# The sample's eight tokens leave the head of the input projection: packed product behind block 0, parked in DRAM, finished in the first gather phase

### Which function is being tuned?

```
xn   = rmsnorm(x)
proj = xn @ w_in                    # 1024 x 2472: q_nope, q_pe, ckv, kpe, fq, fk, fv, f_logit
       per-head rmsnorm, rope, ckv = rmsnorm(ckv); k_nope, v = split(ckv @ w_ukv)
o    = [MLA attention (8 heads) | forgetting attention (8 heads)]   # sample: also over its paged cache
h    = x + groupnorm(o) @ w_o
q    = rmsnorm(h) @ w_peer_q        # 8 heads x 2 x 128
       top 16 of 128 sub-keys twice, top 16 of 256 sums -> 128 experts and gates for each token
y    = h + sum_k gate_k * gelu(u[expert_k] . rmsnorm(h)) * v[expert_k]
also returned: the new ckv, kpe, fk, fv and logf rows of prompt and sample
```

### What was edited?

The order becomes blocks 0 to 3, then the sample. Block 0's input is loaded first and its projection runs while `w_in` arrives; block 1 is normalised and turned during it. The sample's input is turned early into an own tile, `xsT`, and multiplied once behind block 0, in four column groups of TensorE beside each other (32 products of 512 and 32 of 106 columns); the raw result is copied from PSUM and stored to DRAM. When 40 tokens of block 0's v gathers are done, it is loaded again into places of the ring that are taken out of it for the rest of that phase; its norms, keys and rows are made there, with its two TensorE steps at tokens 64 and 72. Block 0's keys are expanded behind the first column group of block 1, and its heads are turned in two halves within block 1. The sample's expert numbers are turned at token 101 (before: 110), its u and v rows follow at tokens 110 and 119 (before: 112 and 120).

```diff
+SAMPLE_PLACES, SAMPLE_PLACES_END = [160, 164, 176, 180, 64, 68, 72], 40
-S_U, S_V = 112, 120
+EXPERTS_S_AT, S_U, S_V = 101, 110, 119
...
-        ORDER = [SBLK] + list(range(NB))
+        ORDER = list(range(NB)) + [SBLK]
+        XROWS = [P, BD] + [P] * (NB - 1)
+
+        def projected(t, i, w=512):
+
+            if t == NB:
+                return raw[0:BD, 512 * i:512 * i + w]
+            return ps[0:P, i, 0:w]
...
+            if q == P + SAMPLE_PLACES_END:
+                queue = [e for e in queue if e[0] not in SAMPLE_PLACES]
...
         @block.sync
         def _(sp):
+            sp.dma_start(x_first, x_prompt[0:P, :]).then_inc(x_first_in, 16)
             sp.dma_start(con[:, :], consts).then_inc(const_in, 16)
-            sp.dma_start(gs[:, :], gains.partition_broadcast(P)).then_inc(const_in, 16)
             sp.dma_start(gT[:, :], g_cols).then_inc(const_in, 16)
             sp.dma_start(hb[0:BD, :], x_sample).then_inc(x_in, 16)
-            sp.dma_start(x_first, x_prompt[0:P, :]).then_inc(x_first_in, 16)
+            sp.dma_start(gs[:, :], gains.partition_broadcast(P)).then_inc(const_in, 16)
...
             load_x(2)
+            sp.wait_ge(s_staged, 1)
+            for j in range(4):
+                sp.dma_start(raw_dram[:, 512 * j:512 * j + 512], stage[32 * j:32 * j + BD, 0:512]).then_inc(raw_out, 16)
+                w = TAIL // 4
+                sp.dma_start(raw_dram[:, 2048 + w * j:2048 + w * j + w],
+                             stage[32 * j:32 * j + BD, 512:512 + w]).then_inc(raw_out, 16)
+            load_x(3)
             store_rows(0)
-            load_x(3)
+            load_x(4)
...
+            sp.wait_ge(raw_out, 128)
+            sp.wait_ge(top_done, 2)
+            sp.wait_ge(v_used, SAMPLE_PLACES_END)
+            sp.dma_start(raw[0:BD, :], raw_dram).then_inc(raw_in, 16)
+            sp.dma_start(wkS, w_k).then_inc(raw_in, 16)
+            store_rows(NB)
+
             sp.wait_ge(sc_done, 4 * NB)
+            sp.wait_ge(s_rows, 64)
             sp.dma_start(dcon, dec_consts).then_inc(dec_in, 16)
...
+            def stage_sample():
+                act.wait_ge(s_proj, 1)
+                for j in range(4):
+                    rows = slice(32 * j, 32 * j + BD)
+                    nc.scalar.activation(stage[rows, 0:512], ps[rows, 5, :], ACT.Copy)
+                    last = nc.scalar.activation(stage[rows, 512:512 + TAIL // 4], ps[rows, 6, 0:TAIL // 4], ACT.Copy)
+                last.then_inc(s_staged, 1)
...
             gate_exp(1)
+            tail_group_norms(NB)
+            copy_rotated(NB)
+            query_squares(NB)
+            copy_latents(NB)
+            head_norms(NB)
+            act.wait_ge(rows_out, 80 * (NB + 1))
+            act.wait_ge(s_rows, 64)
             route_copies(2)
...
             top_experts(1)
             open_gates(1)
+            tail_and_keys(NB)
+            queries_and_keys(NB)
             u_phase(1, {8: [lambda: add_y(0)], 30: [lambda: copy_idxT(1)], 38: [lambda: finish_gates(1)],
...
             turn_x(0)
             pe.wait_ge(xnT_done, 1)
-            for c in range(DC):
+            for c in range(DC - 2):
                 pe.wait_ge(win_in[c], 16)
                 for i in PROJ_ORDER:
                     project_in(0, i, c)
-                if c == 3:
+                if c == 1:
                     turn_x(1)
-            pe.wait_ge(xnT_done, 2)
-            pe.wait_ge(fv_done, 1)
+                if c == 5:
+                    turn_x(2)
+            for i in PROJ_ORDER:
+                for c in (DC - 2, DC - 1):
+                    pe.wait_ge(win_in[c], 16)
+                    project_in(0, i, c)
+            pe.wait_ge(xnT_done, 3)
             for c in range(DC):
-                project_in(1, 3, c)
+                for j in range(4):
+                    T_.matmul(ps[32 * j:32 * j + BD, 5, :], xsT[:, BD * c:BD * c + BD], win[:, c, 512 * j:512 * j + 512],
+                              start=(c == 0), stop=(c == DC - 1), tile_position=(0, 32 * j), skip_group_check=True)
+                w = TAIL // 4
+                for j in range(4):
+                    last = T_.matmul(ps[32 * j:32 * j + BD, 6, 0:w], xsT[:, BD * c:BD * c + BD],
+                                     win[:, c, 2048 + w * j:2048 + w * j + w], start=(c == 0), stop=(c == DC - 1),
+                                     tile_position=(0, 32 * j), skip_group_check=True)
+            last.then_inc(s_proj, 1)
             turn_latents_in(0)
...
+            for t in (1, 2):
                 pe.wait_ge(fv_done, t)
                 for c in range(DC):
                     project_in(t, 3, c)
+                if t == 1:
+                    sum_decays(0)
+                    pe.wait_ge(const2_in, 16 * 4)
+                    pe.wait_ge(s_staged, 1)
+                    expand_latents(0)
                 pe.wait_ge(tail_read, t)
...
-            v_phase(0)
+            v_phase(0, {64: lambda: turn_latents_in(NB), 72: lambda: expand_latents(NB)})
...
-                      S_U - 2: turn_experts_s}
+                      EXPERTS_S_AT: turn_experts_s}
```

More of the change, by code:

```diff
@@ L128, in build @@
         x_first = part(48, D)
-        Vs = part(66, 512)
-        sq = [part(72, 2048)] * NB + [part(157.25, 2048)]
+        stage = part(64, 512 + TAIL // 4)
+        sq = [part(72, 2048)] * (NB - 1) + [part(157.25, 2048), part(64, 2048)]
+        raw = part(160, WIN)
+        wkS = part(72, 512)
+        pe9s = [pe9] * NB + [part(169.75, 288).rearrange("p (h d) -> p h d", h=9)]
+        rp9s = [rp9] * NB + [part(170.875, 288).rearrange("p (h d) -> p h d", h=9)]
+        rts = [rt] * NB + [part(172, 288).rearrange("p (i h d) -> p i h d", i=2, h=9)]
+        Qks = [Qk] * NB + [part(173.25, QW)]
+        Kks = [Kk] * NB + [part(178.375, QW)]
         wo_ch = [part(80 + 4 * c, D) if c < 4 else part(128 + 4 * (c - 4), D) for c in range(DC)]
@@ L195, in build @@
         QKB = [7, 5, 6, 7, 5, 6, 7, 5]
-        KVB = [5, 5, 5, 5, 2]
+        KVB = [5, 5, 5, 2, 5]
         OPB = [5, 6, 6, 6]
@@ L236, in build @@
         mrep = sb("mrep", [P, 256])
+        xsT = sb("xsT", [P, DC * BD])
         ptab = sb("ptab", [1, BD * NPG], I32)
@@ L283, in build @@
         proj_ps = sem("proj_ps")
+        raw_out = wo_late_in
+        raw_in = const_in
         sq_done = sem("sq_done")
@@ L360, in build @@
         s_sum = sem("s_sum")
+        s_staged = s_sum
         s_op = sem("s_op")
@@ L365, in build @@
         s_q = sem("s_q")
+        s_proj = s_q
         s_qr = sem("s_qr")
@@ L478, in store_rows @@
                         else [lat_s, kpe_s, fk_s, fv_s, lf_s])
-                fv = V[:, b, 512:1024] if b < NB else Vs[0:n, :]
-                sp.wait_ge(fv_done, t + 1)
+                fv = V[:, b, 512:1024] if b < NB else projected(t, 3)
+                if b < NB:
+                    sp.wait_ge(fv_done, t + 1)
                 sp.wait_ge(qk_done, t + 1)
                 sp.dma_start(outs[0], ckvn[0:n, :]).then_inc(rows_out, 16)
-                sp.dma_start(outs[1], rp9[0:n, 8, :]).then_inc(rows_out, 16)
-                kf = Kk[0:n, H * KM:].rearrange("p (h d) -> p h d", h=H)
+                sp.dma_start(outs[1], rp9s[t][0:n, 8, :]).then_inc(rows_out, 16)
+                kf = Kks[t][0:n, H * KM:].rearrange("p (h d) -> p h d", h=H)
                 sp.dma_start(outs[2].rearrange("t (h d) -> t h d", h=H), kf[:, :, 0:FD]).then_inc(rows_out, 16)
@@ L522, in _ @@
             load_wq_quarter(3)
-            store_rows(4)
+            store_rows(NB - 1)
             sp.wait_ge(sc_ps, 4)
@@ L633, in free_place @@
                 elif before == "queries_s":
-                    pool.wait_ge(s_q, 1)
+                    pool.wait_ge(s_q, 2)
                 else:
@@ L718, in x_squares @@
             def x_squares(t):
-                m = ROWS[ORDER[t]]
-                if t == 1:
+                m = XROWS[t]
+                if t == 0:
                     act.wait_ge(x_first_in, 16)
                 else:
[L724 to L727, removed]
+                    act.wait_ge(x_in, 16 * t)
+                if t > 2:
+                    act.wait_ge(proj_ps, 5 * (t - 2))
+                junk = xn_flat[(1, 0, 0, 1, 0)[t]]
+                nc.scalar.activation(junk[0:m, :], x_of[t][0:m, :], ACT.Square,
                                      accum_out=ssa[0:m, 0:1]).then_inc(sumsq, 1)
@@ L733, in tail_group_norms @@
                 n = ROWS[b]
[L734 to L740, removed]
+                if b < NB:
+                    act.wait_ge(proj_ps, 5 * t + (5 if t == NB - 1 else 1))
+                    nc.scalar.activation(V[0:n, b, 512:1024], projected(t, 3), ACT.Copy).then_inc(fv_done, 1)
+                    act.wait_ge(proj_ps, 5 * t + (5 if t == NB - 1 else 2))
+                else:
+                    act.wait_ge(raw_in, 48 + 32)
+                nc.scalar.activation(sq[t][0:n, 1024:1536], projected(t, 2), ACT.Square)
+                if b < NB:
```

(130 more changed lines are left out.)

57 lines of the change are left out of this document (20 added, 37 removed).

### What did one profiled run look like?

How to read it: one execution, slowest core, us unless ns; L and a number is a source line. 1 busy time by engine, 2 the same in 40 slices (tenths; PEclk the granted TensorE clock), 3 DMA queues, 4 the chain that set the end, 5 groups by cost and what they waited for, 6 DMA issues and landing times.

```text
span 2240.4 us, 31659 instructions
## 1 busy us (share of the span) xinstructions
PE 1682.7 (75%) x11199; PEld 707.8 (32%) x11199; DVE 1121.7 (50%) x2717; ACT 384.0 (17%) x812; POOL 1218.3 (54%) x1076
## 2 busy tenths in 40 slices
PE   8999888795789687789999777787666323236896
PEld 2455766440113343433334333331111000001221
DVE  2544798889305776391006676771000455552272
ACT  1222253311001122311213222310000000000110
POOL 0000074667777688466668787666233544454765
PEclk9999997888999888899999888899788655557997
DMA  5005395899999999999999999999999999999998
GB/s 230 23 21 181 118 372 205 313 408 407 393 409 378 381 377 399 379 353 395 399 399 391 397 399 399 399 367 391 402 401 401 409 404 404 404 405 393 410 385 310
DMA packets 258554, 784.77 MB, mean 350 GB/s; under 512 B 36593, under 2 KB 45450, under 8 KB 254938
## 3 DMA queue, kind: packets, MB, share of 16 engines
q0 software_dynamic: 150784, 547.43, 62.8%
q1 hardware_dynamic: 106442, 231.08, 27.6%
q10 hardware_dynamic: 1168, 4.23, 0.5%
HBM read 775.80 MB, written 6.81 MB: 349 GB/s over the span
## 4 chain that ended last, share of the span: by engine, by line
DMA 36%; PE 27%; POOL 16%; issue 7%; DVE 7%; SPq 7%; ACT 1%; DVEq 0%; POOLq 0%; ACTq 0%
POOL arena L650 15%; DMA arena<-peer_v,idxT 15%; DMA arena<-peer_u,eidx 14%; PE ps L1726 7%; PE ps L2039 6%; DMA arena<-vn_pool 5%; DVE arena L1488 3%; PE ps L2101 3%; PE ps L1966 2%; SPq L564 2%; SPq L567 2%; SPq L562 2%; PE ps L1955 1%; POOL arena L661 1%; PE ps L1841 1%
## 5 line engine op out<-in xcount | busy, mean ns | idle before, releaser
L650 POOL DMA_INDIRECT arena<-peer_u,eidx x512 | 642.9, 1256 | 626.7 <-PE ps L1955 275.1
L1488 DVE CUSTOM_DVE_ANT_0 arena<-arena 128x1024 f32<-128x1024 f32 x512 | 619.6, 1223 | 679.2 <-DMA arena<-peer_u,eidx 676.9
L650 POOL DMA_INDIRECT arena<-peer_v,idxT x512 | 521.6, 1019 | 359.8 <-PE ps L2039 252.6
L2039 PE MATMUL ps<-arena 128*32 128x512 f32 x2048 | 545.6, 638 | 100.7 <-DMA arena<-peer_v,idxT 97.8
L2101 PE MATMUL ps<-arena 128*128 128x512 f32 x512 | 291.0, 696 | 79.5 <-DMA arena<-kpe_pool 77.5
L2170 PE MATMUL ps<-arena 128*32 128x512 f32 x512 | 105.5, 895 | 264.3 <-DMA arena<-vn_pool 263.9
L990 ACT ACTIVATE arena<-ps 128x512 f32<-128x512 f32 x256 | 152.8, 597 | 519.8 <-PE ps L2101 519.7
L2039 PEld LDWEIGHTS ps<-arena 128*32 128x32 f32 x2048 | 104.1, 113 | 414.6 <-DMA arena<-peer_v,idxT 334.3
L1726 PE MATMUL ps<-arena 128*128 128x512 f32 (+3 forms) x400 | 172.7, 586 | 0.8 <-DMA arena<-w_in 0.8
L2101 PEld LDWEIGHTS ps<-arena 128*128 128x128 f32 x512 | 95.7, 207 | 204.0 <-issue 115.6
L2170 PEld LDWEIGHTS ps<-arena 128*32 128x32 f32 x512 | 13.3, 128 | 295.0 <-DMA arena<-vn_pool 148.2
(11 more groups left out here) (316 smaller groups left out, 1529.4 us busy)
## 6 DMA issues: line engine op xcount, KB each, us to landing
arena<-kt_pool SPq DMA_DIRECT2D x256, 320.0 KB
arena<-vn_pool SPq DMA_DIRECT2D x256, 320.0 KB
arena<-w_q SPq DMA_DIRECT2D x16, 1024.0 KB, 20.8
arena<-w_in SPq DMA_DIRECT2D x8, 1236.0 KB, 11.5
arena<-w_o SPq DMA_DIRECT2D x16, 512.0 KB, 10.6
arena<-w_q SPq DMA_DIRECT2D x4, 2048.0 KB, 11.0
arena<-peer_u,eidx POOLq DMA_INDIRECT x512
arena<-peer_v,idxT POOLq DMA_INDIRECT x512, 9.4
```

The costliest lines, as they stand in the source:

```text
L650: pool.indirect_dma_start(place[PLACE[q]], None, table, bass.IndirectOffsetOnAxis(ap=index, axis=0)).then_inc(g[SIGNAL[q]], 16)
L1488: V_.tensor_tensor_reduce(rows, rows, x, 1.0, 0.0, ALU.mult, ALU.add, acc[:, k:k + 1]).then_inc(u_used, 1)
L2039: return T_.matmul(ps[32 * j:32 * j + 32, i, :], W32[:, j, c, :], place[PLACE[q]][:, 512 * i:512 * i + 512], start=(c == 0), stop=(c == 31 ...
```

### How fast was the old version?

| what | us |
|---|---|
| median of 3 runs | 2242.89 (2238.61 to 2243.33) |
| profiled execution | 2242.21, span 2240.4 |
| PE busy | 1682.7 (75% of the span) |
| VectorE busy | 1121.7 (50%) |
| ScalarE busy | 384.0 (17%) |
| GpSimd busy | 1218.3 (54%) |
| moved by DMA | 784.77 MB, mean 350 GB/s |

### Did it help?

New time over old: 0.9924, so faster.

The kernel takes 2226.32 us (median, 2222.65 to 2229.66); before it is 2243.11 us beside it. Ratio 0.9924, 95% interval 0.9908 to 0.9940: 17.0 us faster (13.5 to 20.6). The profiled execution took 2229.66 us, its span is 2227.9 us.

A forecast was written before the change was run, and what follows sets the result against it. It took TensorE, not the weights' load, to bound the kernel up to about 276 us, and full DMA engines from 400 us on. -21 - 2 + 1 + 1 = -21 us gave 2222 us, between 2211 and 2236.

The forecast's parts named there:

- the second: At the kernel's end, turning the sample's expert numbers nine tokens earlier saves perhaps 2 us.
- 2 to take off: Two costs of 1 us each: hardly changed bytes (0.4 MB), and fewer gather places for 88 tokens.
- the first term: In the head, block 1 starts near 64 us instead of 85.64, about 21 us earlier, and the gathers with it.
- That the head is bound by TensorE and block 0 can take the sample's place there: Head: TensorE busy 45.00 of 45.00 us; block 0 starts at about 11 us and ends near 48.
- That the packed sample takes 15 us: Behind block 0: the sample's product in four column groups takes 12.8 + 2.6 = 15 us, at 0.40 each.
- That block 0's expansion and heads stand late enough in block 1 for block 0's vector work: In block 1: block 0's expansion and heads come late enough for its vector work; no size given.
- That a shift of the start arrives whole at the end: DMA engines stay full from 400 us on, so an earlier start of gathers moves the end by the same amount.
- That turning the sample's numbers earlier saves 2 us: At the end GpSimd waits for the sample's expert numbers at 2184.62 us; turning them nine tokens earlier saves perhaps 2 us.
- That fewer gather places cost 1 us: In the gather phase, fewer gather places for 88 tokens may cost 1 us.
- the strongest way to the other side: Gather phase: TensorE waits for the reloaded sample, twelve places run dry, front saves only 8 us: 2250 us; slower 0.08.

### Why the prediction held in its time and erred in its terms

The main cause of the 17.0 us is two gains that add up. The earlier start of the expert gathers, because the sample's 40 products no longer stand ahead of block 0, is worth 10.8 us: so much was left when only the end was set back to the old one. The earlier turning of the sample's expert numbers is worth 8.1 us: so much the kernel before gained from those three constants alone. The forecast had 21 for the first, 2 for the second, and 2 to take off. That its sum came within 4 us of the measured gain is in part luck: the first term was about twice too large, the second four times too small.

*That the head is bound by TensorE and block 0 can take the sample's place there:* right. Block 0's products and the transposes among them run from 14.75 to 52.05 us, 37.3 us, where 36.9 were forecast. They start 3.9 us later than the first products before, because TensorE now needs block 0's whole input normalised and turned first; the forecast had "about 11 us" for that.

*That the packed sample takes 15 us:* right in kind, too high in size. It takes 8.4 us; with the four column groups one behind the other the same products take 32.3, so that packing is worth a factor of 3.85. The 0.40 us a product that the sum used came from a place where only some neighbours differ in their group. The Trainium skill, "TensorEngine Tiling (Array Packing)", section "Theoretical Speedup", gives up to four times for a small dimension of up to 32; 3.85 agrees.

*That block 0's expansion and heads stand late enough in block 1 for block 0's vector work:* right as far as it goes, for TensorE waits in front of neither. But the sum had no wait in block 1 at all, and there is one, which cost about what the packing gave beyond the forecast. Block 1 started 24.9 us earlier, but 1.8 of that is the expansion of the keys that moved into it, and 6.3 were lost in it again. TensorE waits for block 1's own latents. They are late because ScalarE and VectorE have the copies of the second half of block 0's heads ahead of block 1's squares and sums in their order, and those copies wait for TensorE until 91.2 and 91.65 us. With both halves turned together, and nothing else changed, the wait was gone and the first gather started 6.3 us earlier; that kernel was 29.2 us faster than before. So setting the second half behind the next column group of block 1, one part of this change, works against it.

*That a shift of the start arrives whole at the end:* nearly. With the sample's products made twice in the kernel before the start was 31.6 us later and the end 34.4; with the packing undone in the kernel after, 24.3 and 19.8. But from the old head to the new some 8 us are missing: with only the end set back to the old one the first gather moved by 18.7 us and the end by 10.8 (at most 14.6), and with the heads turned together and the wait's place filled by idle products the start, 15.2 us earlier, and the new end (8.1) should have given 23.3 and gave 16.6. With the heads together and no such products nothing is missing (23.1 + 8.1 = 31.2 against 29.2, though its interval is 16 us wide).

Where these 8 us go is only partly seen. In single profiles they are lost in block 0's u phase. The lead of a gather is how much earlier it is issued than in the kernel before; at the first gather of u the lead was 16.7 us in the kernel after and 18.7 with only the end set back to the old one, at the first gather of v 6.3 and 11.4, and at the last gather of all 15.0 (6.3 and the closed gap of 8.65) and 11.3. From the first gather of u to the first of v it took 245.8 to 251.2 us in five profiles with the new head (block 0 first) and 240.8 to 246.2 in three with the old one (the sample first), 4.8 us longer on average; the kernel before has the shortest of all, so part of these falls is its quick profile.

One thing seen in this phase is the clock. In the profile of the kernel after, the lead falls from 15.8 to 9.2 us between the 19th and the 25th gather, where the attention of blocks 1 to 3 runs beside the dots (the products of gathered u rows on VectorE) and TensorE is granted half its clock. The windows, that stretch of the kernel after, then the one that answers to it before (the number ahead of the DMA share is the granted clock):

```profile
283.00:313.00 30.00, 29.67 (x114) 23.51 (x114) 23.64 (x48) 11.82 (x36) 18.56 (x15) 0.50 0.78 265
```

```profile
300.00:330.00 30.00, 25.77 (x139) 19.50 (x138) 29.55 (x59) 16.14 (x50) 22.63 (x21) 0.83 0.96 356
```

At 1.2 GHz TensorE is busy for 29.67 of 30 us and VectorE for 23.64 where it was 29.55 before: the dots come later, and GpSimd waits 8.3 us there for them to free places for its gathers, 1.9 before. But the stretch does not come each time with the new head: it stands in two of its five profiles and in none of the three with the old head. With the same head and only the end set back, the clock there was 0.83, as before, and the lead held at 19 us to the 72nd gather, to fall to 11.4 by the first gather of v. The Trainium skill, "TensorE: Matmul & The Clock Gate", part 1, says of the cold start that its share differs from run to run, since the gate watches the engine in a rhythm of its own. These two profiles, one instruction stream up to the end, differ too, but in the middle of a kernel, and no run here shows whether the reason is the same. Whether the stretch of half clock is the reason for the missing 8 us in the medians stays open, as no run here could hold the clock. That TensorE stood still in block 1 is not seen to be the reason: with idle products in place of the wait the kernel took as long.

*That turning the sample's numbers earlier saves 2 us:* this step of the sum failed most, by a factor of four. It was read from the chain of waits, where VectorE's turning is 0.18 us and the time between it and the next gather 0.26. The chain shows only who ended last; at that point it runs through TensorE's work for the last tokens and tells nothing of the engine that had stopped. GpSimd's own rows had it: 8.65 us idle for this one number, with the DMA share at 0.59. Where the DMA engines are the bound, the time in which they run dry is what an earlier release gives back, and the constants alone gave 8.1 us.

*That fewer gather places cost 1 us:* right, or less. The first v phase, which loses the seven places after 40 tokens, took 164.7 us from its first to its last gather, 163.3 before (163.5 to 164.7 in five profiles with the change to the head, 163.3 to 164.0 in three without), and no gather in it waited more than 0.31 us in either. So the strongest way to the other side, places run dry and TensorE waiting for the reloaded sample, did not come: TensorE's two steps for the sample, at 604.75 and 613.17 us, have no wait for the sample in front.

### What carries over to other kernels?

Where transfers bound the rest of a kernel, look for the idle time of the engine that issues them, in its own timeline and beside the DMA share, and not only at the chain of waits: three constants that closed one gap of 8.65 us were worth three quarters of a rebuilt head. When a stage is moved earlier, read the program order of every engine that feeds it: here copies for an old block, waiting on a third engine, held the squares of the next one, and putting the two halves together gave back 6.3 us of the start. And test a shift of the start by itself before counting on it: doubling a cheap piece of work (31.6 us later, 34.4 slower) shows what it is worth.

### What did the runs show of the hardware that was not expected?

Four column groups of 8 columns each, in float32, ran beside each other almost without loss: 32.3 us one behind the other, 8.4 packed. After the wait in block 1 TensorE's next 16 instructions took 8.51 us where 16 took 6.87 without a wait. The granted clock over those 16 was 0.81. And one instruction stream, the same up to the end of the kernel, showed TensorE granted 0.50 for 30 us in one profile and 0.83 at the same place in another; the lead of the gathers fell there by 6.6 us in the first and held in the second.
